# Tiles at multiples of 64 bytes, an earlier turn of the minima, and tables loaded at the end of stages, in a hybrid decoder layer

### What does this kernel compute?

```python
hn = _rmsnorm(h, g_mix[i])
proj = hn @ w_in[i]                       # 1024 x 2848
...                                       # 8 heads: compressed, selected, window branches, gated
...                                       # 8 heads: softmax with cumulative log forget gate
mixed = concat([_rmsnorm(o_nsa, beta_nsa[i]), _rmsnorm(o_fox, beta_fox[i])])
h = h + mixed @ w_out[i]
u = _rmsnorm(h, g_ffn[i])
h = h + _hier_moe(u, ...)                 # 16 experts, top-1 group, top-2 experts
v_ple = _rmsnorm(h, g_ple[i])
h = h + sigmoid(v_ple @ w_ple_gate[i] + b_ple_gate[i]) * (p[i] @ w_ple_proj[i])
return _rmsnorm(h, g_final)
```

### What does the change do?

Scope's `sb` puts a filler of 32 bytes behind a tile whose size leaves 1 to 32 bytes over a multiple of 64. The turn of the first head's minima, its copy and its DMAs stand behind the last token tile but one of the third chunk, no more behind the last. The third chunk's low parts are made two by two at tiles 4 and 5 of the second, ahead of the gates' steps. ScalarE runs an Exp on one column at the end of the projection and a Sqrt on one column at the end of attention. TensorE runs 14 matmuls without a use ahead of the mix's first transposes and 4 behind them.

```diff
     def sb(self, name, shape, dt=F32):
-        return self.ctx.enter_context(self.nc.sbuf_tensor(f"{self.name}_{name}", shape, dt))
+        tile = self.ctx.enter_context(self.nc.sbuf_tensor(f"{self.name}_{name}", shape, dt))
+        used = math.prod(shape[1:]) * (2 if dt is BF16 else 4)
+        if 0 < used % 64 <= 32:
+            self.ctx.enter_context(self.nc.sbuf_tensor(f"{self.name}_{name}_fill", [P, 8], F32))
+        return tile
...
# projection, ScalarE, third chunk
-                act.wait_ge(T["min_turned"], 1)
-                nc.scalar.activation(mT0, ring[3][0:3 * NT, 0:P], ACT.Copy).then_inc(T["min_copied"], 1)
-                act.wait_ge(T["min_copied"], 1)
-                act.wait_ge(T["row_set"], 2)
-                for q in range(NT // 2, NT):
-                    act.dma_start(q_two0[R_MIN:R_MIN + 3, q * P:(q + 1) * P].bitcast(F32),
-                                  mT0[q * 3:(q + 1) * 3, :].bitcast(F32)).then_inc(T["row_in0"], 16)
+                    if t == NT - 2:
+                        act.wait_ge(T["min_turned"], 1)
+                        nc.scalar.activation(mT0, ring[3][0:3 * NT, 0:P], ACT.Copy).then_inc(T["min_copied"], 1)
+                        act.wait_ge(T["min_copied"], 1)
+                        act.wait_ge(T["row_set"], 2)
+                        for q in range(NT // 2, NT):
+                            act.dma_start(q_two0[R_MIN:R_MIN + 3, q * P:(q + 1) * P].bitcast(F32),
+                                          mT0[q * 3:(q + 1) * 3, :].bitcast(F32)).then_inc(T["row_in0"], 16)
+                act.wait_ge(one_set, 1)
+                nc.scalar.activation(one[:, 1:2], one[:, 0:1], ACT.Exp)
...
# projection, VectorE, chunks 0 and 1
                         if n:
+                            if NT - VP <= t < NT - VP // 2:
+                                for part in (0, 1):
+                                    v_split(n + 1, 2 * (t - (NT - VP)) + part)
                             gates((n - 1) * NT + t)
-                        if t >= NT - VP:
+                        elif t >= NT - VP:
                             v_split(n + 1, t - (NT - VP))
...
# projection, TensorE, third chunk
-                pe.wait_ge(T["joined"], 1)
-                pe.wait_ge(T["min_taken"], len(listed) - 3)
-                nc.tensor.transpose(ring[len(listed) % 4][0:3 * NT, 0:P], mx0[:, 0:3 * NT], ident
-                                    ).then_inc(T["min_turned"], 1)
+                            if t == NT - 2:
+                                pe.wait_ge(T["joined"], 1)
+                                pe.wait_ge(T["min_taken"], len(listed) - 3)
+                                nc.tensor.transpose(ring[len(listed) % 4][0:3 * NT, 0:P], mx0[:, 0:3 * NT], ident
+                                                    ).then_inc(T["min_turned"], 1)
...
# attention: a tile, and ScalarE's last instruction
+        root = sc.sb("root", [P, 1])
...
+                nc.scalar.activation(root[:], c[:, K_ONE:K_ONE + 1], ACT.Sqrt)
...
# mix, TensorE
+                spin(nc, ps_l[:], K, 14)
                 turn(0)
+                spin(nc, ps_l[:], K, 4)
                 for i in range(NT + 2):
...
# called, as it was before
def spin(nc, out, K, n):
    for _ in range(n):
        nc.tensor.matmul(out, K["c"][:, K_ID:K_ID + P].bitcast(BF16)[:, 0:P], K["c"][:, 0:2 * P].bitcast(BF16),
                         start=True, stop=True)
```

More of the change, by code:

```diff
@@ L21 @@
 from contextlib import ExitStack
+import math
 import numpy as np
```

### What does the profiler show before the change?

The page is one execution under the profiler, slowest core; times in us unless marked ns, Lnnn a source line. Parts: engine busy times, 40 slices in busy tenths (PEclk is TensorE's granted clock), DMA queues, the critical chain, the costliest instruction groups (busy, mean ns, idle before and its releaser), DMA issues. The chain is left out here.

```text
span 1458.1 us, 23291 instructions
## 1 busy us (share of the span) xinstructions
PE 1351.1 (93%) x7589; PEld 1134.6 (78%) x7592; DVE 775.8 (53%) x1575; ACT 620.3 (43%) x936; POOL 191.7 (13%) x219
## 2 busy tenths in 40 slices
PE   5899999989999999999889977999999999948996
PEld 4688888878888888888778864788888888836775
DVE  4834113645555554444354236678655767846652
ACT  5312111223333333444443223578644766745542
POOL 2100000204221122334000000000000000011100
PEclk9999999988999999999989978999999999969998
DMA  7333232121111112453033219699976989883411
GB/s 260 79 107 88 96 106 72 53 59 45 23 30 23 38 45 45 117 133 75 29 111 123 87 58 337 255 341 400 367 259 245 353 310 360 314 304 132 172 60 43
DMA packets 110993, 224.36 MB, mean 154 GB/s; under 512 B 17469, under 2 KB 44461, under 8 KB 110910
## 3 DMA queue, kind: packets, MB, share of 16 engines
q1 hardware_dynamic: 96694, 180.90, 37.2%
q0 software_dynamic: 10272, 30.57, 6.1%
q10 hardware_dynamic: 3944, 11.81, 2.2%
HBM read 178.66 MB, written 36.24 MB: 147 GB/s over the span
## 5 line engine op out<-in xcount | busy, mean ns | idle before, releaser
L1411 ACT ACTIVATE att_prob<-att_ps_s 128x512 f32<-128x512 f32 (+1 forms) x240 | 134.6, 562 | 241.4 <-PE att_ps_s L1341 197.6
L1455 DVE CUSTOM_DVE_ANT_0 att_ps_m<-att_ps_m,tok_maskb 128x128 f32<-128x128 f32 (+3 forms) x260 | 111.0, 474 | 144.4 <-PE att_ps_m L1288 141.5
L2079 DVE TENSOR_TENSOR exp_g_lo<-exp_g_raw,exp_g_hi 128x1024 fp32r<-128x1024 f32 x128 | 146.8, 1217 | 13.4 <-ACT exp_g_hi L1988 11.9
L1359 PE MATMUL att_ps_o<-tok_vsw,att_prob 128*128 128x65 f32 x1056 | 144.3, 279 | 0.8 <-DVEq L1499 0.5
L138 PE MATMUL moe_ps_g<-exp_g_hi,moe_xT_hi 128*128 128x512 f32 x336 | 136.6, 406 | 4.1 <-DVE exp_g_lo L2079 2.5
L1359 PEld LDWEIGHTS att_ps_o<-tok_vsw,att_prob 128*128 128x128 f32 x1056 | 136.7, 198 | 4.0 <-ACT att_prob L1411 1.0
L139 PE MATMUL moe_ps_g<-exp_g_lo,moe_xT_hi 128*128 128x512 f32 x336 | 134.4, 400 | 0.0
L140 PE MATMUL moe_ps_g<-exp_g_hi,moe_xT_lo 128*128 128x512 f32 x336 | 134.1, 399 | 0.0
L1988 ACT ACTIVATE exp_g_hi<-exp_g_raw 128x1024 fp32r<-128x1024 f32 x128 | 123.6, 1046 | 21.5 <-issue 11.5
L138 PE MATMUL prj_ps_w<-prj_hT_hi,att_w_hi 128*128 128x512 f32 x256 | 103.3, 403 | 5.5 <-ACT att_w_hi L485 2.3
L139 PE MATMUL prj_ps_w<-prj_hT_lo,att_w_hi 128*128 128x512 f32 x256 | 102.5, 400 | 0.0
(11 more groups left out here) (464 smaller groups left out, 2913.9 us busy)
## 6 DMA issues: line engine op xcount, KB each, us to landing
exp_g_raw<-in_w_gate_e SPq DMA_DIRECT2D x128, 256.0 KB, 5.0
exp_g_raw<-in_w_up_e SPq DMA_DIRECT2D x128, 256.0 KB, 5.3
exp_d_raw<-in_w_down_e SPq DMA_DIRECT2D x64, 512.0 KB, 10.2
y_rows<-moe_y ACTq DMA_DIRECT2D x21, 512.0 KB, 6.4
att_w_raw<-in_w_in SPq DMA_DIRECT2D x16, 512.0 KB, 4.0
att_w_raw<-feat SPq DMA_DIRECT2D x30, 256.0 KB, 5.3
feat<-att_w_out POOLq DMA_DIRECT2D x14, 512.0 KB, 2.9
y_rows<-moe_zeros SPq DMA_DIRECT2D x10, 512.0 KB, 11.2
```

The source lines that it names most:

```text
L1359: last = nc.tensor.matmul(ps_o[:, u % 2, (q % 4) * HV:(q % 4 + 1) * HV], prob[:, b % PT, at + (q - qa) * P:at + (q - qa + 1) * P], value(k ...
L1411: nc.scalar.activation(prob[:, b % PT, 0:w], ps_s[:, b % ST, 0:w], ACT.Exp, scale=-1.0).then_inc(expd, 1)
L1455: last = nc.vector.tensor_tensor_reduce(p[:, at:at + w], p[:, at:at + w], K["maskb"][:, mask_at:mask_at + w], 1.0, -2.0 * NEG, ALU.add, AL ...
L2079: nc.vector.tensor_tensor(g_lo[:, ch % GR], g_raw[:, ch], g_hi[:, ch % GR].bitcast(F32), ALU.subtract).then_inc(s_glo, 1)
```

### How fast was the old version?

| | |
|---|---|
| median of three runs | 1459.96 us |
| profiled execution | 1460.15 us, span 1458.1 us |
| granted TensorE clock, mean | 0.961 |
| TensorE matmul busy | 1351.1 us, 93% |
| VectorE busy | 775.8 us, 53% |
| ScalarE busy | 620.3 us, 43% |
| GpSimd busy | 191.7 us, 13% |
| DMA | 224.36 MB, mean 154 GB/s |

### What was expected?

TensorE was taken as the bound over most of the span, nearly all in three-matmul products of 512 columns. Gains of 16.9 + 2 + 1.3 + 1.5 + 3, about 25 us, gave 1436 us, range 1427 to 1457.

### Faster or slower?

About level: a run takes 0.43% less time than it did.

The changed kernel takes 1453.66 us (median of 20 runs, 1448.17 to 1464.4), the kernel before 1461.69 us in the same comparison (20 runs, 1451.88 to 1466.15). The ratio is 0.9957, 95% interval 0.9941 to 0.9972: 6.3 us less (4.1 to 8.6). The profiled execution spans 1451.2 us at a mean granted clock of 0.965; TensorE's matmuls are busy 1351.5 us (before 1351.1).

The account below looks back on a forecast made before the run.

Parts of the forecast that it names:

- the fill gives all tiles one offset, so I expect 389 ns everywhere: Projection, experts and finish: products of 512 columns fall from 394 to 396 ns to the mix's 389 ns.
- the 16.9 us that the prediction counted for these products: Large three-matmul products on TensorE's own path outside the mix: equal offsets save 6, 7, 7 or 5 ns per product.
- The 2 us estimated for attention: Attention: the fill adds perhaps 2 us of gain, an estimate.
- The low parts ahead of the gates: Third value chunk: the 3.4 us wait ends, but a new wait of the minima leaves 1.3 us of gain.
- The wait that the prediction put against it: Behind the first value tile: the minima wait for GpSimd's low part of the query, cutting the 3.4 us to 1.3.
- The turn of the minima: Between projection and attention: part of the 5.9 us stop goes, 1.5 us; the exponential table's load stands against it.
- The mix's start: Mix: the 1.28 us square-root table load leaves the path and spins hold the clock for first products, 3 us together.
- The fear that fourteen spins at the half clock delay the transposes: Mix's first transposes: delayed; with the 6 ns not from offsets, leaves 1457 us; no chance of its own given.

### Why was the prediction right or wrong?

Said: faster, 1436 us, from 25 us of gain, 19 of them because every product of 512 columns would come down to the mix's 389 ns. Measured: 1453.66 us, ratio 0.9957, about 6 us.

**The step that failed: "the fill gives all tiles one offset, so I expect 389 ns everywhere".** The reading behind it was half right. That a product's time goes by how its operands lie to each other was so, and the mix was the stage to read it from. But the fill makes starts equal modulo 64 bytes, and what counts is the distance modulo 256. The main cause of the missing gain is that the fill left the operands of the experts 192 and those of the projection 128 bytes apart, and moved the good distance from the mix to the finish: three of the four stages stood at 233 ns from product to product, against 227 to 228 at distance 0. Distances are moving start minus stationary start, modulo 256; the time is the mean from one start to the next in the full-clock stretches of each trace:

| stage | before: distance, ns | changed: distance, ns | four more fillers: distance, ns |
|---|---|---|---|
| projection (768 matmuls) | 32, 233.3 | 128, 232.6 | 0, 226.9 |
| mix (384) | 0, 227.3 | 128, 232.7 | 0, 227.3 |
| experts, gate and up (1008) | 224, 233.2 | 192, 233.4 | 0, 227.7 |
| experts, down (504) | 224, 233.3 | 192, 233.2 | 0, 227.1 |
| finish (384) | 32, 233.3 | 0, 227.8 | 0, 228.1 |

With four more fillers, which put all at distance 0, the kernel took 1439.14 us (ratio 0.984, 0.9819 to 0.9861), 14.5 us below the changed kernel's 1453.66; with every start moved on by 32 bytes besides, it took 1439.62. So the 16.9 us that the prediction counted for these products were nearly there to be had (15.6 us by the first and last columns of the table), and the change didn't reach them. By products it gave 384 x 5.5 ns = 2.1 us in the finish and took 384 x 5.4 ns = 2.1 us in the mix; the 768 x 0.7 ns = 0.5 us in the projection aren't firm, as two further kernels with the same layout have 233.2 and 233.3 ns there. The 2 us estimated for attention were not there: behind its first 27 to 34 us, from its 101st product of probabilities and values to the last, it takes 369.0 us before, 368.7 after and 368.7 with four more fillers.

The Trainium skill, SBUF — State Buffer (A bandwidth-pool intuition that's wrong), lists a second, independent read port for the weight loads. The traces show all the same that 6 ns per matmul come and go with the distance between the two operands; where the two reads would meet, no run here shows.

**The low parts ahead of the gates: right in direction, too small (1.3 us said, 3.4 found).** The third value chunk takes 33.0 us before and 29.6 after, 29.5 to 29.6 in the five further kernels that keep the early low parts, and 32.9 with the fillers alone. The second chunk, which takes the work in, has 24.5 us before, 24.6 after and 24.6 to 25.2 in the five. In the timeline before, the last low part runs into GpSimd's work on the first head's query:

```profile
280.96 2.45 POOL L431 TENSOR_TENSOR att_w_hi<-att_w_raw,att_w_hi 64x1024 fp32r<-64x1024 f32 x1 [52.98 <-ACT att_w_hi L557]
281.30 2.66 DVE L727 TENSOR_TENSOR prj_v_lo<-att_o,prj_v_hi 128x512 fp32r<-128x512 f32 x1
...
284.11 0.36 PE L138 MATMUL prj_ps_w<-prj_v_hi,prj_hT_hi 128*128 128x256 f32 x1 [3.36 <-DVE prj_v_lo L727]
```

It took 2.66 us, the three ahead of it 0.68 to 0.69, and TensorE waited 3.36 us. The Trainium skill, SBUF — State Buffer (SBUF: two separate sides), says that VectorE with two operands in SBUF and GpSimd that reads SBUF take the shared port pair as an exclusive lock, for a whole instruction; the trace agrees: the low part ended 0.55 us behind GpSimd's operation, which had started 0.34 us ahead of it. After, the four low parts run at 0.64 us each while GpSimd is idle, and it is another operation of VectorE, for which TensorE doesn't wait, that meets GpSimd:

```profile
275.22 1.28 DVE L737 TENSOR_TENSOR prj_v_lo<-att_o,prj_v_hi 128x512 fp32r<-128x512 f32 x2
```

```profile
282.88 2.57 POOL L438 TENSOR_TENSOR att_w_hi<-att_w_raw,att_w_hi 64x1024 fp32r<-64x1024 f32 x1 [54.58 <-ACT att_w_hi L564]
283.29 2.70 DVE L774 CAST att_o<-att_o 8x1024 fp32r<-8x1024 f32 x1
```

The wait that the prediction put against it, of the minima for GpSimd's low part, was misread: they begin behind the second value tile, not the first, and TensorE's waits there are 0.3 and 0.2 us.

**The turn of the minima (1.5 us said): right in the trace.** The stop between projection and attention is 1.9 us shorter, 6.01 to 4.07, though the load of the exponential's table stands in it; with the turn alone put back it is 6.5 us, and the kernel takes 1456.47 us (ratio 0.9979, 0.9953 to 1.0005, which overlaps the changed kernel's).

**The mix's start (3 us said): right in direction, 2.2 us in the trace, and nothing that the times show.** The stop ahead of it is 1.0 us shorter, 6.40 to 5.41, of the 1.28 us of the table load. The first tile, from its first transpose to the second tile's, is 1.2 us shorter than before (16.86 to 15.62 us). Without the fourteen and four matmuls without a use (the spins) it is 17.58, but that kernel's time, 1454.62 us (ratio 0.9951, 0.9919 to 0.9982), is not clearly above the changed kernel's. The fear that fourteen spins at the half clock delay the transposes didn't come true in the changed kernel: they took 3.18 us at the full clock, and the transposes started as early without them. It wasn't empty: in the kernel with every start 32 bytes further on, the granted clock over that stop was 0.74, the spins took 4.87 us and the transposes came 1.2 us later.

**What the prediction had no term for: the clock behind a stop.** Attention took 4.2 us less, 3.9 of it in its first 22 us: over its first 24 us the granted clock was 0.79 and not 0.61. Of two levels, 1.2 and 2.4 GHz, that is 2 x (1 - 0.79) x 24 = 10 us and 19 us at the lower. In the profiled executions of the four other kernels with the earlier turn, all with a stop of 4.1 us, it was 0.93, 0.79, 0.72 and 0.64, and in the two others without it, with stops of 5.9 and 6.5 us, 0.60 and 0.50. That all five with the shorter stop lie above all three with the longer one speaks for the turn; but it is one execution each, and the one at 0.50 was the slowest of its ten, so how much of it is the turn and how much chance is open.

The 6 us that were measured fit the moves. Those seen in the trace, 3.4 + 1.9 + 1.0 + 1.2 = 7.5 us, lie inside the 4.1 to 8.6 us of the ratio without attention's quicker start, and the kernel with the moves and no fillers has 0.9968 (0.9944 to 0.9991). The fillers alone have 0.9973 (0.996 to 0.9986), though they change the pace of these products by about nothing in sum: the medians of span times granted clock are 1402.2 us with them and 1402.7 before, so their part goes with a higher granted clock (0.963 against 0.960), for which no run here shows a cause.

### What carries over to other kernels?

When one stage's matmuls are a few ns quicker than another's at the same shape and clock, compare where the two operands begin before rounding anything: here the distance of stationary and moving operand modulo 256 bytes made 6 ns of 233, and four small fillers in the right places gave 14.5 us where a general rounding to 64 bytes left the pace of these products as it was in sum. Before a layout rule is credited with all stages, work out from it which stages get which distance. And a VectorE operation that takes nearly four times its usual time beside GpSimd, 2.66 us for 0.69, is worth moving, not shortening.

### What did the runs show of the hardware?

- A matmul of 512 columns (fp32r) at the full clock took 227 to 228 ns from start to start where stationary and moving operand began a multiple of 256 bytes apart (0 or 256 modulo 512 alike), and 232.4 to 233.4 at the other distances that occur here (32, 128, 192 and 224). These are means of the five groups in the table above, over all eight traces. The absolute start made no difference: three layouts with distance 0, whose operands begin 32 to 128 bytes apart from one layout to the next, all gave 227 to 228.
- The half clock behind a stop lasted differently in executions with the same work there: by the granted clock over attention's first 24 us, an estimated 3 us (0.93) to 17 us (0.64) in five kernels whose stops were all 4.1 us. The Trainium skill, TensorE: Matmul & The Clock Gate (What's actually happening), says the number of matmuls at the lower clock differs between runs of one kernel; the traces, one execution each of kernels that are alike at this place, agree.
- A table load of ScalarE took 1.28 us and kept nobody waiting where it ran beside the last products of a stage: it and the activation behind it ended 0.08 us ahead of VectorE's last output. The Trainium skill, ScalarE: Activation LUTs (What ACT_TABLE_LOAD costs), gives about 1283 ns for it, which the trace matches.
